# Two decoder layers on eight cores: tables packed into few transfers, paged rows fetched after the tables, and the context's keys and values as three products of halves

**Profile.** The page is one execution under the profiler, slowest core; times in us unless marked ns, Lnnn a source line. Parts: engine busy times, 40 slices in busy tenths (PEclk is TensorE's granted clock), DMA queues, the critical chain, the costliest instruction groups (busy, mean ns, idle before and its releaser), DMA issues.

```text
span 417.3 us, 5369 instructions; the slowest of 8 cores (410.7 to 417.3 us)
## 1 busy us (share of the span) xinstructions
PE 381.5 (91%) x2013; PEld 299.3 (72%) x2013; DVE 318.8 (76%) x368; ACT 258.9 (62%) x285; POOL 24.5 (6%) x39
## 2 busy tenths in 40 slices
PE   2699999999978899999999989999899999998991
PEld 1378995565757688888888867777678888886761
DVE  1555556467894999999988778879999999777752
ACT  0433013356524968988767587997788887666632
POOL 1002140000010003000000020200000000000011
PEclk9999999999996989999999999999999999999897
DMA  7999989044976899999999999999999999999101
GB/s 196 334 328 292 341 282 313 22 133 171 279 219 210 269 342 313 345 348 339 346 341 340 333 339 338 335 341 349 319 344 340 347 335 338 342 347 331 60 0 50
DMA packets 20169, 117.81 MB, mean 282 GB/s; under 512 B 2920, under 2 KB 4616, under 8 KB 7600
## 3 DMA queue, kind: packets, MB, share of 16 engines
q1 hardware_dynamic: 18880, 112.59, 80.9%
q0 software_dynamic: 1264, 4.89, 3.5%
HBM read 116.75 MB, written 0.72 MB: 281 GB/s over the span
## 4 chain that ended last, share of the span: by engine, by line
PE 60%; DVE 15%; DMA 13%; ACT 6%; issue 4%; SPq 1%; POOL 0%; DVEq 0%; ACTq 0%; POOLq 0%
PE psum L559 18%; PE psum L881 13%; PE psum L883 13%; PE psum L882 13%; DMA slot_room<-in_weights 10%; DVE low L1414 6%; ACT high L1083 4%; DMA full_room<-in_x 2%; PE psum L830 2%; DVE slot_room L1388 1%; DVE x_low L1511 1%; DVE high_room L1364 1%; DVE high_room L1370 1%; DVE hid_room L1604 1%; DVE ssum L1276 0%
## 5 line engine op out<-in xcount | busy, mean ns | idle before, releaser
L1414 DVE TENSOR_TENSOR low<-slot_room,high 128x2048 fp32r<-128x2048 f32 x88 | 200.6, 2300 | 17.7 <-ACT high L1083 13.6
L1083 ACT ACTIVATE high<-slot_room 128x2048 fp32r<-128x2048 f32 x88 | 167.6, 1915 | 43.9 <-DMA slot_room<-in_weights 21.6
L881 PE MATMUL psum<-high,x_high 128*128 128x512 f32 x224 | 93.4, 417 | 6.5 <-DVE x_low L1511 5.4
L883 PE MATMUL psum<-high,x_low 128*128 128x512 f32 x224 | 88.8, 396 | 0.0
L882 PE MATMUL psum<-low,x_high 128*128 128x512 f32 x224 | 88.5, 395 | 0.0
L881 PEld LDWEIGHTS psum<-high,x_high 128*128 128x128 f32 x224 | 42.8, 191 | 17.9 <-issue 9.1
L881 PE MATMUL psum<-high,hid_high 128*128 128x512 f32 x128 | 51.2, 400 | 0.0
L882 PE MATMUL psum<-low,hid_high 128*128 128x512 f32 x128 | 50.5, 395 | 0.0
L883 PE MATMUL psum<-high,hid_low 128*128 128x512 f32 x128 | 50.4, 393 | 0.0
L883 PEld LDWEIGHTS psum<-high,x_low 128*128 128x128 f32 x224 | 42.8, 191 | 9.6
L882 PEld LDWEIGHTS psum<-low,x_high 128*128 128x128 f32 x224 | 42.9, 192 | 8.0 <-issue 0.5
(11 more groups left out here) (226 smaller groups left out, 369.1 us busy)
## 6 DMA issues: line engine op xcount, KB each, us to landing
slot_room<-in_weights SPq DMA_DIRECT2D x96, 1024.0 KB, 20.4
slot_room<-in_xc SPq DMA_DIRECT2D x3, 512.0 KB, 9.7
slot_room<-in_wq SPq DMA_DIRECT2D x1, 1536.0 KB, 13.5
slot_room<-in_wuq SPq DMA_DIRECT2D x1, 1536.0 KB, 22.3
slot_room<-in_wkv SPq DMA_DIRECT2D x2, 576.0 KB, 7.6
full_room<-in_x SPq DMA_DIRECT2D x4, 132.0 KB, 6.9
slot_room<-in_wuk SPq DMA_DIRECT2D x1, 512.0 KB
slot_room<-in_wuv SPq DMA_DIRECT2D x1, 512.0 KB
```

Of the source, the lines that this page charges most:

```text
L881: pe.matmul(out, high[:, row, :], w_high[:, k, :], start=row == 0, stop=False)
L883: ins = pe.matmul(out, low[:, row, :], w_high[:, k, :], start=False, stop=last and k == 3)
L1083: act.activation(high_of(i)[:], unit_of(i), ACT.Copy).then_inc(high_ready, 1)
L1414: dve.tensor_tensor(low_of(i)[:], unit_of(i), high_of(i)[:].bitcast(F), ALU.subtract).then_inc(low_ready, 1)
```

**Timings so far.**

| what | value |
|---|---|
| time, median of 3 runs | 417.8 us (417.5 to 417.92) |
| the profiled execution's own time, and its span (core 3) | 419.49 us, 417.3 us |
| spans of the other cores in it | 410.7 to 413.5 us |
| TensorE, VectorE, ScalarE, GpSimd busy | 381.5, 318.8, 258.9, 24.5 us |
| moved by DMA, mean rate | 117.81 MB, 282 GB/s |
| granted TensorE clock, 18.3 to 23.0 us, and 23 to 113 us | 0.64, 1.00 |
| DMA rate, 77 to 88 us; 100 to 113 us; 150 to 300 us | 0; 170; 337 to 338 GB/s |
| VectorE busy, 100 to 113 us; 113 to 126.3 us | 10.40 of 13; 12.30 of 13.3 us |
| GpSimd's four operations on the last norm | 411.99 to 413.36 us |

**Computes.**

```python
hc, gc, gb, cq, ckv, kpe = _split_last(a @ w_in, (CONV_W, CONV_W, CONV_W, Q_RANK, KV_RANK, ROPE_DIM))
...
ckv = _rms(ckv, kv_norm)                  # (b, t, 256)
kpe = _rope(kpe, cos, sin)
q = (_rms(cq, q_norm) @ w_uq).reshape(b, t, N_HEADS, NOPE_DIM + ROPE_DIM)
q_lat = jnp.einsum('bthn,rhn->bthr', q_nope, w_uk)
o_lat = attend(q_lat, q_pe, ckv, kpe)     # causal, or over cached pages for samples
y_att = jnp.einsum('bthr,rhv->bthv', o_lat, w_uv)
...
a = _rms(h, prm['norm_mix'][i])           # _rms: x * rsqrt(mean(x*x) + 1e-6) * gain
```

**Modification.**

- The eight small table transfers and the state, the identity and the biases become two transfers (`tables`, `fixed`); the gains ride with the first part of `x`. The attention mask has a semaphore of its own. The cached rows' first four indirect transfers wait for `tables`, the second four for the tile `kv3` and for two new subtractions on GpSimd.
- The norm gain goes into `wkv` (two VectorE operations, 4 x 288 columns each) and no longer into the three context blocks (three operations of 128x1024).
- TensorE does 22 products of ones with ones before the first tile, and ScalarE a small Square.
- Keys and values are three products of halves: highs of the latents, `wuk` and `wuv` on ScalarE, the latents' low on VectorE, the two weight lows on GpSimd.
- Around the first streamed stage the splits are in another order, and the weighting of the sample's output comes ahead of two of VectorE's splits.
- At the end, part of the last norm's sum is formed before its last term, and ScalarE issues the store of the left half.

```diff
-            sp.dma_start(gains[:], a["gains"]).then_inc(gains_loaded, 16)
...
+                if i == 0:
+                    sp.dma_start(input_room[:, 0:last], a["x"][:, 0:last]).then_inc(x_part_loaded[0], 16)
...
             sp.dma_start(xc[:, 2], contexts[:, 2]).then_inc(xc_loaded[2], 16)
+            sp.dma_start(fixed[:], a["fixed"]).then_inc(fixed_loaded, 16)
             conv_unit(0)
             conv_unit(1)
+            sp.dma_start(scratch[:, 0:N_TABLES], a["tables"]).then_inc(tables_loaded, 16)
             sp.dma_start(wuq, rows3(a["wuq"], 3)).then_inc(wuq_loaded, 16)
-            sp.dma_start(ident[:], a["ident"]).then_inc(ident_loaded, 16)
-            sp.dma_start(state, rows3(a["state"], NCH)).then_inc(state_loaded, 16)
-            sp.dma_start(rope, a["rope"].rearrange("p (b s c) -> p b s c", b=4, s=2)).then_inc(att_loaded, 16)
-            sp.dma_start(q_rope, a["q_rope"]).then_inc(att_loaded, 16)
-            sp.dma_start(kv_gain, a["kv_gain"].to_broadcast([P, R])).then_inc(att_loaded, 16)
-            sp.dma_start(mask, a["mask"]).then_inc(att_loaded, 16)
-            sp.dma_start(new_mask, rows3(a["new_mask"], NS)).then_inc(att_loaded, 16)
-            sp.dma_start(flags[:], a["flags"]).then_inc(att_loaded, 16)
-            sp.dma_start(select[:], a["select"]).then_inc(att_loaded, 16)
-            sp.dma_start(turn_sum, a["turn_sum"]).then_inc(att_loaded, 16)
-            for u in (2, 3):
+            sp.dma_start(mask, a["mask"]).then_inc(mask_loaded, 16)
+            for u in (2, 3, 4):
                 conv_unit(u)
...
-            pool.wait_ge(att_loaded, 16 * 8)
+            pool.wait_ge(tables_loaded, 16)
             gather_rows(0)
-            pool.wait_ge(attw_loaded, 48)
+            pool.wait_ge(up_highs_ready, 1)
+            pool.tensor_tensor(wuk_low[:], wuk, wuk_high[:].bitcast(F), ALU.subtract).then_inc(up_lows_ready, 1)
+            pool.wait_ge(up_highs_ready, 2)
+            pool.tensor_tensor(wuv_low[:], wuv, wuv_high[:].bitcast(F), ALU.subtract).then_inc(up_lows_ready, 1)
+
+            pool.wait_ge(tile_full, T["kv3"] + 1)
             gather_rows(1)
...
+            pool.wait_ge(ss_ready, 8)
+            step(pool.tensor_tensor(n_ss(6), n_ss(6), n_ss(8), ALU.add))
+            step(pool.tensor_scalar(n_ss(6), n_ss(6), EPS, None, ALU.add))
             pool.wait_ge(ss_ready, 9)
-            step(pool.tensor_tensor(n_ss(6), n_ss(6), n_ss(8), ALU.add))
             step(pool.tensor_tensor(n_ss(6), n_ss(6), n_ss(9), ALU.add))
-            token_scale(6, 9)
+            step(pool.tensor_tensor(t_rstd(6), n_ss(6), exponent[:], ALU.pow), t_rstd_ready)
...
-            pe.wait_ge(consts_set, 5)
+            pe.wait_ge(ones_set, 1)
+            for i in range(WARM):
+                pe.matmul(bank("ct")[:, 0:P], ones[:], ones[:], start=True, stop=True)
+            pe.wait_ge(consts_set, 4)
...
-                pe.wait_ge(xc_ready, b + 1)
+                pe.wait_ge(xc_loaded[b], 16)
                 for k in range(KD):
-                    ins = mm(bank(t)[:, 0:KV], xc[:, b, k, :], wkv[:, k, :], k, KD)
+                    if b == 0 and k % 4 == 0:
+                        pe.wait_ge(wkv_ready, k // 4 + 1)
+                    ins = mm(bank(t)[:, 0:KV], xc[:, b, k, :], wkv_scaled[:, k, :], k, KD)
...
+            def split_products(t, high, low, other_high, other_low):
+
+                for k in range(2):
+                    pe.matmul(bank(t), high(k), other_high[:, k, :], start=k == 0, stop=False)
+                    pe.matmul(bank(t), high(k), other_low[:, k, :], start=False, stop=False)
+                    ins = pe.matmul(bank(t), low(k), other_high[:, k, :], start=False, stop=k == 1)
+                close(t, ins)
...
-                for k in range(2):
-                    ins = mm(bank(t), wuk[:, k, P * i:P * i + P], ckvT[:, k, :], k, 2)
-                close(t, ins)
+                split_products(t, lambda k: wuk_high[:, k, some], lambda k: wuk_low[:, k, some], ckvT_high, ckvT_low)
...
+            act.wait_ge(ckvT_ready, 4)
+
+            full("q1")
+            act.activation(ckvT_high[:], ckvT, ACT.Copy).then_inc(ckvT_high_ready, 1)
+            act.wait_ge(attw_loaded, 48)
+            act.activation(wuk_high[:], wuk, ACT.Copy).then_inc(up_highs_ready, 1)
+            act.activation(wuv_high[:], wuv, ACT.Copy).then_inc(up_highs_ready, 1)
...
-            split_highs(3)
+            split_highs(4)
...
-            boundary(1, 7, 8)
+
+            act.wait_ge(tails_stored, 16)
+            boundary(1, 5, 7)
...
+            act.wait_ge(left_out_ready, 1)
+            act.dma_start(a["y"][:, 0:WIDE], h[:, 0:WIDE]).then_inc(y_stored, 16)
...
+            def scale_weights(i):
+                some = slice(4 * i, 4 * i + 4)
+                dve.wait_ge(wkv_loaded[i], 16)
+                dve.tensor_tensor(wkv_scaled[:, some, :], wkv[:, some, :], across(gains_of(0)[:, some], KV), ALU.mult).then_inc(wkv_ready, 1)
...
+                if i % 2:
+                    scale_weights(i // 2)
...
-                dve.tensor_tensor(xc[:, b], xc[:, b], across(gains_of(0), P), ALU.mult).then_inc(xc_ready, 1)
...
-            split_lows(1)
-            x_split_low(0, 0, 4, Y[:, 0:4, :], 2)
             full("cc")
             step(dve.tensor_copy(n_scale, bank("cc")[:, 0:4]), free("cc"))
             for s in range(NS):
-                step(dve.tensor_scalar(weighted[:, s, :], select[:], n_scale[:, 2 * s:2 * s + 1], None, ALU.mult), weighted_ready)
+                step(dve.tensor_scalar(weighted[:, s, :], select, n_scale[:, 2 * s:2 * s + 1], None, ALU.mult), weighted_ready)
+            x_split_low(0, 0, 4, Y[:, 0:4, :], 2)
             outputs(3)
+            split_lows(1)
```

More of the change, by code:

```diff
@@ L89 @@
 SLOTS, HIGHS = 12, 5
+WARM = 22
 USED = {1: 1, 2: 0, 3: 1, 4: 1, 5: 0}
@@ L120 @@
 PLAN = plan_slots()
-G_V, G_Q, G_TAP, N_GAINS = 7, 64, 67, 79
+G_V, G_Q, G_TAP, N_GAINS = 7, 64, 67, 80
+N_FIXED = P + S + 2 + 2 * NS * NCH + GR
+N_TABLES = 4 * 2 * ROPE + P + R + P + NS * P
 def build(nc, a):
@@ L157, in build @@
         h = sb("h", [P, D])
-        full_room = sb("full_room", [P, 2 * D])
+        input_room = sb("input_room", [P, N_GAINS + 2 * D])
+        gains, full_room = input_room[:, 0:N_GAINS], input_room[:, N_GAINS:]
         x_room = sb("x_room", [P, 4 * D])
@@ L181, in build @@
         bank = lambda t: psum[:, T[t] % BANKS, :]
+        part = parts(fixed)
+        ident, select, flags = part(P), part(S), part(2)
+        state = rows3(part(2 * NS * NCH), NCH)
+        bias = part(GR)
         slots = [slot_room[:, UNIT * i:UNIT * (i + 1)] for i in range(SLOTS)]
         lows = [halved(f"low{i}", "slot_room", UNIT * i, UNIT) for i in range(SLOTS)]
-        highs = [halved(f"high{i}", "high_room", UNIT * i, UNIT) for i in range(4)] + [halved("high4", "full_room", 0, UNIT)]
+        highs = [halved(f"high{i}", "high_room", UNIT * i, UNIT) for i in range(4)] + [halved("high4", "input_room", N_GAINS, UNIT)]
         x_high = [halved(f"x_high{i}", "x_room", 2 * D * i, KD, P) for i in range(2)]
@@ L216, in build @@
         ckvT = rows3(part(2 * KEYS), 2)
+        names_of_halves = ["wuk_high", "wuv_high", "wuv_low", "ckvT_high", "ckvT_low"]
+        wuk_high, wuv_high, wuv_low, ckvT_high, ckvT_low = (
+            halved(n, "slot_room", 5 * D + D * i, 2, KEYS) for i, n in enumerate(names_of_halves))
+        wuk_low = halved("wuk_low", "slot_room", 8 * UNIT + 4 * KEYS + 4 * H * VD, 2, H * NOPE)
         part = parts(high_room[:, 0:UNIT])
-        rope = part(4 * 2 * ROPE).rearrange("p (b s c) -> p b s c", b=4, s=2)
-        q_rope, kv_gain, kv_sq = part(P), part(R), part(R)
+        kv_sq = part(R)
         rot = part(2 * 4 * ROPE).rearrange("p (s b c) -> p s b c", s=2, b=4)
         q_pairs = part(H // 2 * 2 * NS * TD).rearrange("p (i o s t) -> p i o s t", i=H // 2, o=2, s=NS)
-        turn_sum = part(P)
         xc_sum = rows3(part(NCTX * P), NCTX)
@@ L234, in build @@
         mask = part(KEYS)
-        tails = part(6 * NCH).rearrange("p (c i t) -> p c i t", c=NCH, i=3)
+        tails = sb("tails", [P, 6 * NCH])[:].rearrange("p (c i t) -> p c i t", c=NCH, i=3)
         part = parts(high_room[:, 3 * UNIT:4 * UNIT])
@@ L254, in build @@
         sample_y = part(NCH * NS * TD)
+        part = parts(scratch)
+        rope = part(4 * 2 * ROPE).rearrange("p (b s c) -> p b s c", b=4, s=2)
+        q_rope, kv_gain, turn_sum = part(P), part(R), part(P)
+        new_mask = rows3(part(NS * P), NS)
         line = scratch[0:1, 0:512]
@@ L298, in build @@
         rows_loaded = [sem(f"rows_loaded{s}") for s in range(NS)]
-        stored = sem("stored")
+        kv_stored = sem("kv_stored")
+        tails_stored = sem("tails_stored")
         v_stored = sem("v_stored")
@@ L304, in build @@
         bank_free = [sem(f"bank_free{i}") for i in range(BANKS)]
+        ones_set = sem("ones_set")
+        spare_set = sem("spare_set")
         consts_set = sem("consts_set")
@@ L329, in build @@
```

(72 more changed lines are left out.)

81 lines of the change are left out of this document (37 added, 44 removed).

**Outcome.** Change in run time: -1.4%.

The changed kernel took 411.8 us (median of 4, 410.8 to 413.0) against 417.9 us for the kernel before (417.5 to 418.4) on the same chip: a ratio of 0.9855, 95% interval 0.9819 to 0.9891, about 6 us less. On a second chip, beside two of the experiments, the ratio was 0.9910 (0.9879 to 0.9942), with medians of 413.2 and 419.1 us. Medians here leave out the slow executions that a kernel has now and then, which lie some per cent over its others, the slowest of them with a lower granted clock on half of the cores. The ratios and their intervals are the recorded ones; quotients of the medians lie up to 0.5% off them (0.986 on the second chip).

A forecast was written before the change was run, and what follows sets the result against it. TensorE's own queue bounds 18.4 to about 88 us, mostly VectorE's to 126 us, then streamed weights, splits and products alternate. 3.3 + 1.8 + 2.9 - 0.5 + 1.5 - 0.5 + 0.8 = 9.3 us; a little taken back: 408.8 us (405.0 to 413.0).

The forecast's parts named there:

- The start: First context tile: gain in the weights saves about 3.3 us of waiting for VectorE, a closed gap 1.8 us of clock.
- The clock term: Sixteen records behind the first context tile's gap: 5.84 us at clock 0.64 against 4.04 us later, so 1.8 us gained.
- the packed transfers: Packing the tables: off the chain, as TensorE did not wait for them, so no gain counted.
- Keys and values as halves: Keys and values: three half products take 0.69 us against 0.87 us plain; sixteen save 2.9 us, 0.5 us given back.
- the highs and lows fall on engines with room: Splits for keys and values: done while TensorE does cv2 and turns the pages, with 0.5 us given back.
- The middle: Weighting ahead of a 2.29 us split frees the sample's tail perhaps 1.5 us earlier; 0.5 us of keys k3 lost.
- The end: End of the kernel: two GpSimd operations and one issue off the chain, 0.8 us gained.
- May take back a little: After 150 us the DMA runs at full rate and may take back a little of the gain.
- The strongest way to the other side: GpSimd's late subtractions or gather make TensorE wait over 9 us at keys and second sample's pages: 419.5 us; slower 0.03.

**Why the prediction was right and wrong.**

The kernel went from 417.9 to 411.8 us mainly because TensorE reaches the transposition of the sample's cached pages 6.6 us sooner, and the first product with streamed weights gains another 3.4 us on the stretch before it. The largest part of the 6.6 us, 4.3 us, is the norm gain, which VectorE now multiplies into the weights and no longer into the blocks that TensorE waited for. Keys and values as products of halves, which were forecast to add to this, cost 5.0 us: with them alone undone, on one chip, the kernel took 408.2 us instead of 413.2 us. The forecast of 408.8 us (405 to 413) held the time, by errors that partly cancelled. Against the 9.1 us that it forecast, the median core of the traces gained 3.1 us and the slowest core 6.3 us. Faster had a chance of 0.95; if that means by more than 2%, it was too high, as the ratio was 0.9855 (0.9819 to 0.9891). Point by point, with starts on TensorE as medians of the cores:

- **The start, forecast 5.1 us (3.3 us of waiting, 1.8 us of clock): 6.6 us, right in kind and a little small.** In the slowest core the first context tile had waited 3.95 us for VectorE to multiply it by the norm gain, and then took 5.84 us at a granted clock of 0.64; now it waits 0.55 us and takes 4.15 us at 1.00. The clock term was the slowest core's: in five of the eight cores the tile had taken 4.15 us before as well. The pages come at 54.5 instead of 61.0 us. Putting only the gain back into the context blocks cost 4.3 us there, and all nine executions with it back were slower than all seven of the changed kernel beside them, by 2.6 us in the median. The other 2.3 us arise before the first context tile. Leaving out only the 22 products of ones cost 0.4 to 0.7 us there. The rest was not tested; the first part of the weights is requested at 1.17 us instead of 1.64 us, as the gains no longer have a transfer of their own ahead of it, and the first tile starts at 8.1 instead of 8.7 us. The prediction had the packed transfers at nothing. By the Trainium skill, TensorE: Matmul & The Clock Gate, "What's actually happening", TensorE idles at 1.2 GHz and works at 2.4 GHz; the traces agree with the two levels, with a product of 512 columns every 0.43 us behind a long wait and every 0.23 us later. But not every wait cost the clock: before the change one of 3.12 us did not, and one of 2.23 us in another core did.
- **Keys and values as halves, forecast 2.4 us gained: wrong, and this is the step that failed.** The prediction had the price of the products right: 0.23 us each, so that sixteen save 2.9 us. What failed was "the highs and lows fall on engines with room". VectorE had the latents' low to form first, behind a wait for ScalarE's high, and began its last convolution rows 1.6 us behind the start of the pages, against 0.2 us in a kernel without that low. There it met GpSimd's two subtractions (2.35 and 2.38 us), which held up the short VectorE operations that ran beside them: two of 0.36 us took 2.45 and 2.31 us. VectorE then emptied PSUM late, TensorE stood for 5.6 us among the page transpositions, and its clock fell to half for the keys. From the pages to the first scores the lead shrank from 6.6 to 2.0 us. With plain products and the subtractions kept for no purpose, the one core whose VectorE was caught sent its first streamed product at 126.8 us, the others at 117.6 to 119.4 us; the time of that kernel, however, was that of plain products without subtractions (416.4 and 415.7 us on one chip), as few cores were caught. By the Trainium skill, SBUF — State Buffer, "Who interferes with whom", a VectorE instruction with two SBUF inputs contends with a GpSimd instruction that reads SBUF, as they share a port. The traces agree: such operations were stretched, copies from PSUM beside the same subtraction took their usual 0.69 us. An operation with one input in PSUM took its usual 0.29 us in core 0 of the changed kernel (at 59.67 us, beside the second subtraction); a product of an SBUF tensor with a per-partition factor was stretched to 1.90 us.
- **What the halves give where nothing is stretched.** Core 7 of the changed kernel escaped, and needed 17.1 us from pages to scores, against about 17.3 us with plain products. Twelve of the sixteen products lie there, which should save 2.2 us, but it waited 1.1 us for a bank and 1.2 us for the low of the keys' weights. With the subtractions moved to VectorE nothing was stretched, yet the first streamed product came 1.8 us later than with plain products. So the 2.9 us were not to be had in this place in any form that was tried.
- **The middle, forecast 1.0 us: too small.** From the scores to the first streamed product the time fell from 49.0 to 45.6 us in nearly every core, and to 45.9 us with plain products, so the halves have little part in it. TensorE's wait for the weighting fell from 3.52 to 1.22 us, and the eight products behind it took 1.05 us instead of 1.89 us, as the clock stayed up there. The prediction counted only the wait.
- **The end, forecast 0.8 us: 0.4 us** from the last embedding product to the last instruction (14.8 to 14.4 us): right in kind, too large.
- **"May take back a little" behind 150 us, 0.2 us in the sum: it took 2.9 us.** From the first streamed product to the last embedding product the median core needed 269.7 us before and 272.6 us after. With plain keys it took 271.8 us, and 273.0 us in the changed kernel beside it, so the halves are at most a part of it. TensorE waits 4.1 to 5.4 us in all for VectorE's squares ahead of the hidden transpositions (cores 0, 1, 2 and 6), where it waited 0.2 to 0.8 us before, and it waits so with plain keys too (4.2 us in core 1); its waits for the lows of `x` fell from 4.3 to 5.4 us to 1.7 us. The stream of weights runs at full rate in both. This points to the new order of the splits, but that was not tested.
- **The slowest core.** By medians of cores the profiled executions differ by 3.1 us, by the slowest core by 6.3 us. Core 3 before took 153.8 us between the two embeddings, where the others took 149.3 to 151.5, with a granted clock of 0.89 from 380 to 395 us. On the second chip, over twelve executions of the kernel before and seven of the changed one, the median of the eight spans went from 412.8 to 409.2 us and the longest from 416.9 to 411.2 us. So about 3.6 us came in the typical core, and 2 us more in the slowest one, which is the one that is timed; why the slowest core gains more is open. By the recorded ratios the gain there was 0.9%, against 1.4% on the first chip.

The strongest way to the other side in the prediction, that GpSimd's subtractions come so late that TensorE waits for over 9 us, was near the truth in place but not in kind: they hurt not by being late but by what they did to VectorE.

**What to carry to other kernels.**

Before work is put on an engine "with room", look at what the neighbours do at that time and where their inputs lie: here a GpSimd operation of 2.35 us that reads SBUF cost VectorE about 2 us per overlap, and TensorE more than that through banks and clock: two VectorE operations of 4.8 us together, 0.7 us alone, stood behind 5.6 us of waiting, with keys at half clock behind it. Move an elementwise factor from many data tiles to the weights they meet, if the first tile waits for it: here that was worth 4.3 us where TensorE reaches the sample's pages and 2.6 us at the end. Count a gap on TensorE together with the slower products behind it: at the start the clock added 1.7 us to a wait of 3.95 us in the slowest core (and nothing in five of the eight), in the middle 0.8 us to one of 3.52 us.

**What the runs showed of the hardware that was not expected.**

- One program showed the stretching of VectorE's operations beside GpSimd's subtractions in seven cores of an execution and not in the eighth, whose VectorE was done with them 0.05 us before GpSimd began: first scores at 74.4 to 77.8 us there and at 71.3 us here. The first operation caught cost about 3 us at the first scores, a second one about 2 us more.
- VectorE's stretched operation ended 0.02 to 0.2 us after GpSimd's, whatever its own length (0.16 to 0.36 us alone), as if held rather than slowed. Operations that had begun 0.11 and 0.14 us before GpSimd's kept their 0.35 and 0.36 us; one that had begun 0.01 us before it took 2.50 us.
